# Dropping 64 one-column activations that switch ScalarE's function tables

### Which function is being tuned?

```python
    xbc, new_ssm_buf = causal_dwconv(xbc, ssm_buf, ssm_dw_w, ssm_dw_b)
    xbc = jax.nn.silu(xbc)
...
    cum = jnp.cumsum(dtc * a.reshape(g, r).astype(f32), axis=2)
    xdt = xc * dtc[..., None]
    seg = cum[:, :, :, None] - cum[:, :, None]
...
    decay = jnp.exp(jnp.where(mask, seg, -jnp.inf))
    cb = jnp.einsum('bcqgn,bckgn->bcqkg', cc, bc)
    y_intra = jnp.einsum('bcqkgr,bckgrp->bcqgrp', cb[..., None] * decay, xdt)
...
    y = y + ssm_d[:, None] * xs
    y = y.reshape(bsz, L, SSM_DIM) * jax.nn.silu(z)
    y = rmsnorm(y.reshape(bsz, L, SSM_GROUPS, SSM_DIM // SSM_GROUPS), 1.0).reshape(bsz, L, SSM_DIM) * ssm_norm_g
```

### What was edited?

The function `swap`, its two calls in each step and its tile `wrm` are removed. `swap` ran a Silu or an Exp on one column of `epsb`, which served nothing but to have the table of that function loaded; the compiler puts an ACT_TABLE_LOAD in front of an activation whose function is not in the table loaded last.

```diff
-    wrm = sb("wrm", [128, 2], F32, r0)
...
-            def swap(n, j):
-
-                e.activation(out=wrm[:, j:j + 1], in_=epsb, func=AF.Exp if j else AF.Silu).then_inc(*act_done.up("wrm", n, j))
-
...
                 if n < 31:
-                    swap(n, 0)
                     item("p", n + 1, 0)
...
                 if n < 31:
                     item("z", n + 1, 1)
-                    swap(n, 1)
                 if 1 <= n < 33:
                     epi(n - 1, 1)
```

### Where does the old version spend its time?

The page is one execution under the profiler, slowest core; times in us unless marked ns, Lnnn a source line. Parts: engine busy times, 40 slices in busy tenths (PEclk is TensorE's granted clock), DMA queues, the critical chain, the costliest instruction groups (busy, mean ns, idle before and its releaser), DMA issues.

```text
span 1383.5 us, 29280 instructions; the slowest of 8 cores (1369.6 to 1383.5 us)
## 1 busy us (share of the span) xinstructions
PE 1291.1 (93%) x8604; PEld 679.4 (49%) x8604; DVE 767.8 (55%) x1519; ACT 747.1 (54%) x1470; POOL 569.2 (41%) x613
## 2 busy tenths in 40 slices
PE   5887998888889999999999999999989999999997
PEld 2443454455445555555555555555534444444443
DVE  1362577985127878677777868777772222111133
ACT  1241554576457887787788778877752111111143
POOL 1110242400236666665666667565640002222255
PEclk9898999998799999999999999999999999999999
DMA  9979554413222444445253443544238323152066
GB/s 283 237 142 145 139 98 122 79 27 103 66 53 50 115 101 110 104 103 140 68 132 88 114 102 88 140 96 116 56 96 255 82 40 106 27 104 46 1 210 231
DMA packets 125521, 152.66 MB, mean 110 GB/s; under 512 B 29374, under 2 KB 105406, under 8 KB 121242
## 3 DMA queue, kind: packets, MB, share of 16 engines
q1 hardware_dynamic: 112410, 104.70, 25.0%
q0 software_dynamic: 12960, 46.08, 20.3%
HBM read 155.76 MB, written 43.95 MB: 144 GB/s over the span
## 4 chain that ended last, share of the span: by engine, by line
PE 73%; DVE 8%; DMA 7%; SPq 5%; issue 4%; ACT 2%; POOL 1%; DVEq 0%; ACTq 0%; POOLq 0%
PE ps L732 21%; PE ps L875 12%; PE ps L878 8%; PE ps L728 7%; PE ps L1012 4%; PE ps L479 4%; DMA wa<-w_ada 4%; SPq L2437 3%; PE ps L764 2%; DVE bst L1548 1%; PE ps L549 1%; PE ps L755 1%; PE ps L773 1%; PE ps L840 1%; DVE Y L1555 1%
## 5 line engine op out<-in xcount | busy, mean ns | idle before, releaser
L732 PE MATMUL ps<-hT,rb 128*128 128x512 bf16 x1536 | 362.3, 381 | 0.0
L732 PEld LDWEIGHTS ps<-hT,rb 128*128 128x128 bf16 x1536 | 147.6, 98 | 164.5 <-issue 4.0
L1342 ACT ACTIVATE sgc<-ps 128x512 f32<-128x512 f32 (+1 forms) x80 | 40.9, 522 | 237.4 <-PE ps L878 232.0
L728 PE MATMUL ps<-xpad,Dg 128*128 128x512 bf16 x512 | 133.1, 383 | 5.8 <-POOL xpad L2236 5.4
L479 PE MATMUL ps<-wv,hT 128*128 128x512 bf16 (+1 forms) x544 | 127.0, 392 | 3.3 <-DVE hT L1483 3.2
L2244 POOL TENSOR_TENSOR Hd<-HT,dt_all 128x256 f32<-128x256 f32 x128 | 84.9, 663 | 109.8 <-DVE HT L1851 105.5
L875 PE MATMUL ps<-yn,rc 128*128 128x512 bf16 x512 | 115.7, 379 | 0.0
L1258 ACT ACTIVATE xact<-ps,KF 128x512 bf16<-128x512 f32 x128 | 87.6, 684 | 45.7 <-PE ps L728 43.8
L1965 DVE TENSOR_TENSOR sgc<-ps,sgc 128x512 f32<-128x512 f32 (+1 forms) x40 | 23.2, 597 | 147.0 <-ACT sgc L1342 147.0
L1253 ACT ACTIVATE xpad<-ps 128x512 bf16<-128x512 f32 x128 | 76.4, 597 | 42.8 <-PE ps L732 25.8
L1836 DVE SCALAR_TENSOR_TENSOR MT<-ps,cbm 128x512 bf16<-128x512 f32 x128 | 87.1, 681 | 16.3 <-ACT ps L1268 16.3
(11 more groups left out here) (268 smaller groups left out, 2516.5 us busy)
## 6 DMA issues: line engine op xcount, KB each, us to landing
h0f<-st_h SPq DMA_DIRECT2D x64, 256.0 KB, 4.2
o_hs<-h0f SPq DMA_DIRECT2D x64, 256.0 KB, 2.8
wa<-w_ada SPq DMA_DIRECT2D x12, 1024.0 KB, 20.3
rb<-w_wg POOLq DMA_DIRECT2D x8, 1536.0 KB, 12.4
xt<-xp SPq DMA_DIRECT2D x16, 512.0 KB, 12.5
h0T<-st_hT POOLq DMA_DIRECT2D x32, 256.0 KB, 4.1
ynd<-ynst SPq DMA_DIRECT2D x32, 256.0 KB, 2.7
yn<-ynd SPq DMA_DIRECT2D x4, 2048.0 KB, 20.5
```

Source lines behind the costliest of these rows:

```text
L728: ins = e.matmul(bank, lhsT=Dg[:, j, tap, :], rhs=xpad[u % 2][:, j, tap:tap + 512], start=(tap == 0), stop=(tap == 3))
L732: ins = e.matmul(bank, lhsT=w[:, kc, c0_:c0_ + 128], rhs=hT[:, kc, blk(s)], start=(kc == 0), stop=(kc == 7))
```

### What were the times without the change?

| | |
|---|---|
| time, median of 3 runs | 1396.25 us |
| time of the profiled execution | 1385.08 us |
| its span, slowest core | 1383.5 us |
| spans of the 8 cores | 1369.6 to 1383.5 us |
| TensorE matmul busy | 1291.1 us (93%), 8604 instructions |
| ScalarE busy | 747.1 us (54%), 1470 instructions |
| VectorE busy | 767.8 us (55%) |
| GpSimd busy | 569.2 us (41%) |
| TensorE's share of the chain that ended last | 73% |

### What was expected?

TensorE was taken to bound the kernel in the SSM stage. 1396.25 + 28.5 (late Silu) + 3 (late Ln) - 2 (earlier evictions) = 1426 us; predicted 1425 us, range 1409 to 1440.

### Did it help?

Slower: a run takes 2.6% more time than it did.

The changed kernel takes 1431.76 us (median of 4 runs, 1423.03 to 1433.78) beside 1395.74 us of the kernel before (1393.78 to 1396.57). The ratio is 1.0255, 95% interval 1.0213 to 1.0297: it is slower, by 36 us.

What follows compares the result with a forecast made beforehand.

Steps and rivals of the forecast that it cites:

- TensorE bounds the stage: SSM stage: matmuls keep TensorE busy 159.18 of 160 us, so a wait taken off brings under 1% of the stage.
- the way to a faster kernel: SSM stage: TensorE absorbs the late Silu in its queue, ScalarE releases banks earlier, 1393 us; chance of faster 0.05.
- The loads don't go away: ScalarE: the 63 loads of 1283 ns return at a unit's first Silu and first Ln, after the wait for data.
- The late Silu: Silu of item c, channel block 2: result comes 0.92 us after TensorE wants it, 31 units, 28.5 us.
- The late Ln: Ln after a unit's sums: starts 0.5 us later, bank wanted only a projection later; 0.1 us per unit, 3 us.
- Earlier evictions: Evictions of the projections come sooner without the load ahead of them; 2 us taken off.

### Why was the prediction right, and where its terms were off?

The time went from 1395.74 to 1431.76 us, ratio 1.0255 (1.0213 to 1.0297). The forecast was 1425 us, 1409 to 1440. **The main cause of the loss is that the table load for Silu now starts only when the data of the Silu of channel block 2 are there, and TensorE, which had next to no pause in the SSM stage before, has to wait for that result before it can transpose it.** With only the one-column Silu dropped the stage lengthened by 33.9 of the 36.6 us, and with both one-column activations kept and a mere 1.44 us of Copies put ahead of this Silu it lengthened by 38.2 us. The next projection needs the PSUM bank that the same Silu frees, so no run tells whether it would have held TensorE at the same point without the transposes.

- **TensorE bounds the stage, so nothing is to be won there.** This held. It was busy 159.18 of 160 us at full clock, so 0.8 us in 160 was all that any relief of ScalarE could give back. The 14.0 us less of work on ScalarE bought nothing, and the way to a faster kernel (TensorE works through the late Silu, and ScalarE frees banks earlier, 1393 us) did not come about: TensorE had 29.3 us of idle time ahead of the transposes where it had 0.0.
- **The loads don't go away, they move behind the wait for data.** This held. In the trace after, 61 loads of 1283 ns stand at the first Silu and the first Ln of a unit, with 12.4 and 26.4 us of idle before them that TensorE ended. The Trainium skill, page "ScalarE: Activation LUTs", section "What ACT_TABLE_LOAD costs", has about 1283 ns for the load, which the trace agrees with, and some 1380 ns of drain besides, 2.66 us for a switch. By that figure the loss at the Silu would be an estimated (2.66 - 0.2) x 31 = 76 us. The traces show 1.29 or 1.30 us from the start of the load to the start of the Silu, and 33.9 us in all with only this load moved; the measurement decides, and no drain is seen here.
- **The late Silu: 0.92 us in each of 31 units, 28.5 us.** The mechanism was right and the term was too small: measured with this load alone moved, 1.09 us, 33.9 us. The step that was mis-sized is the one from "the Silu ended 0.36 us before the transposes" to a slack of 0.36 us. TensorE doesn't start when the Silu ends. After a wait it started 0.24 us later (668.81 to 669.05), so the slack of the unit read was only 0.12 us. Nor is one unit all units: with the hand-over taken off, core 0 of the kernel before has 0.05 to 0.13 us of slack in 22 of 31 units, 0.22 in one and 0.33 to 0.37 in the other 8. In the mean over the units, delays of 0.44 us (one Copy), 1.29 us (the load) and 1.44 us (three Copies) each cost 0.2 us less than their length.
- **The late Ln: 0.1 us in each unit, 3 us.** The size held, 2.7 us beside the late Silu, and 4.0 us of stage length with only the one-column Exp dropped, but not the spread: it costs 0.20 to 0.28 us in half of the units, where the second projection behind it finds its bank still being read, and nothing in the half where TensorE has matmuls of the sample sequences to do first. (By the whole time that kernel lost 0.35 to 0.78%, 5 to 11 us; what exceeds the stage's 4 us is not explained.)
- **Earlier evictions give 2 us back.** No gain shows. From the start of one unit's transposes to the start of the convolution matmuls just ahead of the next unit's transposes it took 18.95 us in both kernels, in a unit where the late Ln costs nothing. And with only the load for Silu moved, the stage lost 1.09 us in a unit, the 1.29 us of the load less the 0.2 us of slack, as with the Copies, which moved no load; an earlier eviction would have had to make it less.

The sum was 29.5 us against the stage's 36.6: it lacked 5.4 us at the Silu, where hand-over time was taken for slack, and 2 us of a gain that did not come, and had 0.3 us too much at the Ln.

### What carries over to other kernels?

A tiny activation that only calls for a table is not waste when it stands where its engine would idle: it takes the load's 1.28 us out of the path of a result that another engine waits for. What counts is whose wait ends last at the place where the load would land otherwise; here one of the two places cost 34 us and the other 3 to 4, at about the same number of loads (31 and 30). When you read slack from a timeline, take off the time between the end of a result and the start of the engine that waits for it, which you get from a place where that engine does wait, and read it in more than one unit: here it ran from 0.05 to 0.37 us.

### What did the runs show of the hardware that was not expected?

The hand-over from ScalarE to TensorE took 0.24 us from the Silu's recorded end, and 0.14 us in the case of the Ln (599.51 to 599.65). Both hardly vary: on core 0 of the changed kernel the transposes start 0.93 or 0.94 us after the start of the Silu of 0.69 us in 29 of 31 units, and with only the one-column Exp dropped the projection starts 0.14 or 0.15 us after Ln in each unit where Ln holds it. What makes the two differ is not shown.

A switch of tables cost 1.29 or 1.30 us from the load's start to the next activation's start, whether ScalarE was idle before the load, as in the changed kernel, or busy up to it, as in the kernel before, where the load starts 0.01 or 0.02 us after the recorded end of the activation ahead:

```profile
632.49 0.60 ACT L1263 ACTIVATE zs<-ps 128x512 bf16<-128x512 f32 x1 [0.78 <-PE ps L784]
633.11 1.28 ACT L1347 ACT_TABLE_LOAD   x1
634.40 0.20 ACT L1347 ACTIVATE wrm<-epsb 128x1 f32<-128x1 f32 x1
```
